# Hybrid decoder layer on eight cores: three chunks in the prelude, tiles 0 and 1 in quarters, other tiles without add trees, fewer ones-matmuls

**Profiler page.** How to read it: one execution, slowest core, us unless ns; L and a number is a source line. 1 busy time by engine, 2 the same in 40 slices (tenths; PEclk the granted TensorE clock), 3 DMA queues, 4 the chain that set the end, 5 groups by cost and what they waited for, 6 DMA issues and landing times.

```text
span 1701.9 us, 27347 instructions; the slowest of 8 cores (1694.3 to 1701.9 us)
## 1 busy us (share of the span) xinstructions
PE 1594.0 (94%) x8400; PEld 765.2 (45%) x8400; DVE 1212.4 (71%) x3493; ACT 632.8 (37%) x845; POOL 363.9 (21%) x507
## 2 busy tenths in 40 slices
PE   2788989999998999799999999999999999999995
PEld 0334434555455556444444444444444444444442
DVE  6457779889766458645358987777876777777877
ACT  3766555455451224244364420144002420054212
POOL 5000007666300024745500000000000000000100
PEclk9899999999999999999999999999999999999998
DMA  9856335556672635376634555555555555555835
GB/s 155 161 92 99 52 69 97 110 121 127 127 122 50 124 82 125 55 121 198 105 58 77 88 87 86 89 88 85 91 89 88 89 86 90 87 88 87 135 65 198
DMA packets 48635, 171.91 MB, mean 101 GB/s; under 512 B 6320, under 2 KB 8816, under 8 KB 43376
## 3 DMA queue, kind: packets, MB, share of 16 engines
q0 software_dynamic: 30000, 125.78, 45.4%
q1 hardware_dynamic: 18496, 44.39, 8.6%
HBM read 278.32 MB, written 17.60 MB: 174 GB/s over the span
## 4 chain that ended last, share of the span: by engine, by line
PE 78%; DMA 6%; DVE 6%; POOL 4%; issue 2%; ACT 2%; SPq 1%; DVEq 0%; POOLq 0%; ACTq 0%
PE PA L1031 21%; PE PB L1031 20%; PE PA L724 18%; PE PA L925 4%; PE PA L766 3%; PE PA L730 3%; DMA arena<-w_hist 3%; DMA arena<-rowt 2%; PE PA L899 1%; PE PB L652 1%; DMA arena<-slabs 1%; POOL arena L549 1%; PE PB L925 1%; POOL arena L551 1%; DVE arena L1399 1%
## 5 line engine op out<-in xcount | busy, mean ns | idle before, releaser
L1031 PE MATMUL PA<-arena 128*128 128x512 bf16 x1792 | 394.3, 379 | 1.9 <-DVE arena L1915 1.2
L724 PE MATMUL PA<-arena 128*128 128x512 bf16 x1728 | 393.5, 382 | 0.5 <-ACT arena L1156 0.5
L1031 PE MATMUL PB<-arena 128*128 128x512 bf16 x1664 | 365.3, 379 | 2.2 <-DVE arena L1816 1.5
L1031 PEld LDWEIGHTS PA<-arena 128*128 128x128 bf16 x1792 | 175.1, 98 | 214.5 <-issue 5.0
L1560 DVE SCALAR_TENSOR_TENSOR arena<-PB,arena 128x128 bf16<-128x128 f32 x896 | 195.7, 284 | 87.0 <-PE PB L652 86.5
L1031 PEld LDWEIGHTS PB<-arena 128*128 128x128 bf16 x1664 | 162.7, 98 | 199.0 <-issue 3.2
L724 PEld LDWEIGHTS PA<-arena 128*128 128x128 bf16 x1728 | 165.4, 98 | 185.5 <-issue 6.1
L1915 DVE TENSOR_TENSOR arena<-arena,PA 128x512 f32<-128x512 f32 x184 | 119.3, 684 | 35.3 <-PE PA L1031 28.8
L1524 DVE TENSOR_TENSOR arena<-arena 128x2048 bf16<-128x2048 bf16 (+1 forms) x96 | 105.8, 1103 | 29.3 <-ACT arena L1141 21.8
L766 PE MATMUL PA<-arena 128*128 128x512 bf16 x512 | 117.4, 383 | 4.1 <-DVE arena L1582 4.1
L1330 ACT ACTIVATE arena<-PA 128x512 f32<-128x512 f32 x16 | 9.4, 585 | 290.8 <-PE PA L1031 290.8
(11 more groups left out here) (250 smaller groups left out, 1983.4 us busy)
## 6 DMA issues: line engine op xcount, KB each, us to landing
arena<-slabs POOLq DMA_DIRECT2D x146, 512.0 KB, 6.1
arena<-xp POOLq DMA_DIRECT2D x31, 1024.0 KB, 10.6
arena<-w_uv POOLq DMA_DIRECT2D x4, 2048.0 KB, 17.4
arena<-xT SPq DMA_DIRECT2D x16, 512.0 KB, 13.7
yT<-arena SPq DMA_DIRECT2D x32, 256.0 KB, 2.4
tab<-arena SPq DMA_DIRECT2D x8, 768.0 KB, 11.6
arena<-tab SPq DMA_DIRECT2D x8, 768.0 KB, 5.6
arena<-w_hist POOLq DMA_DIRECT2D x4, 1024.0 KB, 31.0
```

The costliest lines, as they stand in the source:

```text
L724: i = e.matmul(bank[2 * (k % 2) + h], lhsT=xr[n % 4][:, 2048 * cc + 128 * kk:2048 * cc + 128 * kk + 128], rhs=Wssm[:, kk, 512 * h:512 * h ...
L1031: o = e.matmul(bank_of(u, m), lhsT=w_[:, i, :], rhs=X[:, i, :], start=(first and i == 0), stop=(i == 7), skip_group_check=not first)
```

**Timings so far.**

| | us |
|---|---|
| median of three runs | 1905.31 |
| lowest, highest | 1704.66, 1978.61 |
| profiled execution, its own time | 1703.68 |
| its span, slowest core | 1701.9 |
| its spans, all cores | 1694.3 to 1701.9 |
| TensorE busy | 1594.0 (94%), 8400 matmuls |
| VectorE busy | 1212.4 (71%) |
| ScalarE busy | 632.8 (37%) |
| GpSimd busy | 363.9 (21%) |
| HBM read, over the span | 278.32 MB, 174 GB/s with the writes |

**Reference program.**

```
h = rmsnorm(x); z = h @ w_in            # 2048 -> 3 * 1024
a = gelu(S5(z_ssm)); a = a * sigmoid(a @ glu_w + glu_b)
b = gelu(u) * (causal 128x128 mix of layernorm(gelu(v)))
x = x + concat(rmsnorm(a), rmsnorm(b)) @ w_out
x = x + relu(rmsnorm(x) @ w_up)**2 @ w_down     # 2048 -> 8192 -> 2048
y = rmsnorm(x)
```

**Change tried.** Tiles 0 and 1 are loaded in quarters beside the weights, in a layout with a block's two chunks side by side, and chunks 0, 1 and 2 are built in one pass, block by block, chunk 2 in banks 4 and 5. Their squares are taken in quarters. `DIRECT` is now 1, 7, 8, 10, 11 and 12 in place of 6, 7 and 8. Three small loads (`perm`, `sgub`, `Dsh`) are issued behind the stores of `rowt`. The squares of the residual are taken 1,024 wide, and VectorE adds four tiles of them (`squares4`), later pairs (`squares2`), before a matmul with ones sums them; the second half of the last sums stays one matmul a piece. The cut diff leaves out renamed semaphores and counts, and the host's matching reorder of the tiles.

```diff
@@ -208,7 +208,7 @@
         tmpP = [A(68 + 2 * i, 512, F32) for i in range(4)]
-        sqh = [A(68 + i, 512) for i in range(2)]
+        sqn = [A(68 + 2 * i, 1024) for i in range(4)]
...
@@ -276,7 +276,14 @@
         NWT = 12
-        DIRECT = (6, 7, 8)
+        DIRECT = (1, 7, 8, 10, 11, 12)
+        KC = 3
+        def tile_count(n):
+            return 16 * (n // 4 + (n % 4 > 1))
+        def first_bank(k):
+            return 4 if k == 2 else 2 * (k % 2)
...
@@ -344,20 +351,20 @@
             e.dma_start(out=BH, in_=BH_d[:, :]).then_inc(s_BH, 16)
-            e.dma_start(out=perm[:], in_=perm_d[:, :]).then_inc(s_misc, 16)
-            e.dma_start(out=sgub[:], in_=sgub_d[:, :]).then_inc(s_misc, 16)
-            e.dma_start(out=Dsh[:], in_=Dsh_d[:, :]).then_inc(s_misc, 16)
...
             e.wait_ge(s_row, 32)
+            e.dma_start(out=perm[:], in_=perm_d[:, :]).then_inc(s_row, 16)
+            e.dma_start(out=sgub[:], in_=sgub_d[:, :]).then_inc(s_row, 16)
+            e.dma_start(out=Dsh[:], in_=Dsh_d[:, :]).then_inc(s_row, 16)
...
-            e.wait_ge(s_w[3], 32)
+            e.wait_ge(s_w[3], 16)
             for i in range(8):
@@ -421,12 +428,12 @@
         def pool(e):
-            e.dma_start(out=cstb[:], in_=cstb_d[:, :]).then_inc(s_cstb, 16)
-            by_k = lambda ap: ap.rearrange("p (c k f) -> p c k f", c=2, k=16)
             for j in range(4):
-                e.dma_start(out=by_k(xr[0])[:, :, 4 * j:4 * j + 4, :], in_=by_k(xp_d[0])[:, :, 4 * j:4 * j + 4, :]).then_inc(s_w[j], 16)
+                for n in range(2):
+                    e.dma_start(out=xr[n][:, 1024 * j:1024 * j + 1024], in_=xp_d[n, :, 1024 * j:1024 * j + 1024]).then_inc(s_x01[j], 16)
                 e.dma_start(out=Wssm[:, 4 * j:4 * j + 4, :], in_=wh_d[:, 4096 * j:4096 * j + 4096].rearrange("p (k c) -> p k c", k=4)).then_inc(s_w[j], 16)
+                if j == 0:
+                    e.dma_start(out=cstb[:], in_=cstb_d[:, :]).then_inc(s_cstb, 16)
             npc = Count()
@@ -443,7 +450,7 @@
-            for n in range(1, 4):
+            for n in range(2, 4):
                 piece(n)
@@ -619,13 +626,13 @@
                 e.wait_ge(s_sq, n + 1)
-                if n:
+                if n >= 2:
                     e.wait_ge(s_tree, tcount(n))
...
                     for kk in range(last):
-                        i = e.matmul(bank[7][:, 2 * (n % 2) + cc:2 * (n % 2) + cc + 1], lhsT=sqr[n % 2][:, 2048 * cc + 128 * kk:2048 * cc + 128 * kk + 128], rhs=ones_bf[:, 0:1], start=(kk == 0), stop=(kk == last - 1))
+                        i = e.matmul(bank[7][:, 2 * (n % 2) + cc:2 * (n % 2) + cc + 1], lhsT=sqr[n % 2][:, 256 * kk + 128 * cc:256 * kk + 128 * cc + 128], rhs=ones_bf[:, 0:1], start=(kk == 0), stop=(kk == last - 1))
                 i.then_inc(s_ssq, 1)
@@ -694,34 +701,38 @@
                 if cc == 0 and k < 56:
-                    if n:
-                        e.wait_ge(s_xr[n % 4], 16 * (n // 4 + (n % 4 > 0)))
+                    if n > 1:
+                        e.wait_ge(s_xr[n % 4], tile_count(n))
                 if k == 56:
                     e.wait_ge(s_xr[0], 112)
-                    e.wait_ge(s_xr[1], 128)
+                    e.wait_ge(s_xr[1], 112)
                     e.wait_ge(s_x3, 16)
-                if k >= 2:
+                if k > KC:
                     e.wait_ge(s_zt, k - 1)
+                elif k == KC:
+                    e.wait_ge(s_zt, 2)
                 v0, v1 = vplan(k)
...
                     for j in range(4):
-                        e.wait_ge(s_wsd, 4 * j + 4)
-                        for c2 in range(2):
-                            for h in range(2):
-                                for kk in range(4 * j, 4 * j + 4):
-                                    i = e.matmul(bank[2 * c2 + h], lhsT=xr[0][:, 2048 * c2 + 128 * kk:2048 * c2 + 128 * kk + 128],
+                        e.wait_ge(s_x01[j], 32)
+                        if j == 3:
+                            ssum(0)
+                            ssum(1)
+                        for kk in range(4 * j, 4 * j + 4):
+                            e.wait_ge(s_wsd, kk + 1)
+                            for c2 in range(KC):
+                                for h in range(2):
+                                    i = e.matmul(bank[first_bank(c2) + h], lhsT=xr[c2 // 2][:, 256 * kk + 128 * (c2 % 2):256 * kk + 128 * (c2 % 2) + 128],
                                                  rhs=Wssm[:, kk, 512 * h:512 * h + 512], start=(kk == 0), stop=(kk == 15))
-                            if j == 3:
-                                i.then_inc(s_z, 1)
-                        if j == 2:
-                            ssum(0)
-                if k < 2:
+                                if kk == 15:
+                                    i.then_inc(s_z, 1)
+                if k < KC:
                     continue
...
                         for kk in range(16):
-                            i = e.matmul(bank[2 * (k % 2) + h], lhsT=xr[n % 4][:, 2048 * cc + 128 * kk:2048 * cc + 128 * kk + 128],
+                            i = e.matmul(bank[2 * (k % 2) + h], lhsT=xr[n % 4][:, 256 * kk + 128 * cc:256 * kk + 128 * cc + 128],
                                          rhs=Wssm[:, kk, 512 * h:512 * h + 512], start=(kk == 0), stop=(kk == 15))
@@ -744,7 +755,7 @@
                             uwt(UB.index(k // 2))
-                if cc == 0 and n < 4:
+                if cc == 0 and 2 <= n < 4:
                     ssum(n)
@@ -926,10 +937,21 @@
-            def sums(j, start, stop, t):
-                e.wait_ge(s_sq2, j + 1)
-                e.matmul(bank[6 + t], lhsT=ones_bf[:], rhs=(sqh if j < 32 else sqf)[j % 2], start=start, stop=stop).then_inc(s_sum, 1)
+            def sum4(q):
+                e.wait_ge(s_qs, 3 * q + 3)
+                for t in range(2):
+                    e.matmul(bank[6 + t], lhsT=ones_bf[:], rhs=sqn[3][:, 512 * t:512 * t + 512], start=(q == 0), stop=(q == 3)).then_inc(s_sum, 1)
+            def sum2(p):
+                e.wait_ge(s_qs, 13 + p)
+                e.matmul(bank[6], lhsT=ones_bf[:], rhs=sqf[1], start=(p == 0), stop=(p == 7)).then_inc(s_sum, 1)
+            def sum1(r):
+                e.wait_ge(s_sq2, 33 + r)
+                e.matmul(bank[7], lhsT=ones_bf[:], rhs=sqf[r % 2], start=(r == 0), stop=(r == 15)).then_inc(s_sum, 1)
@@ -961,8 +983,8 @@
                 group(8 + j // 4, t, lambda k, j=j: slab16[8 + j // 4][:, (j // 2) % 2, k, :], msgu)
-                if j >= 2:
-                    sums(j - 2, j < 4, False, t)
+                if j in (11, 19, 27):
+                    sum4((j - 11) // 8)
@@ -1038,16 +1060,13 @@
                         if u == 0:
-                            for t in range(2):
-                                sums(30 + t, False, True, t)
+                            sum4(3)
                         for m_ in ms[:3]:
...
                     if u >= 57 and x == 3:
-                        j = 2 * (u - 57)
                         if u == 57:
                             e.wait_ge(s_ev, ps0(55) + 6)
-                        sums(32 + j, u == 57, False, 0)
-                        sums(33 + j, False, False, 0)
+                        sum2(u - 57)
                     weights(u, m)
...
@@ -1128,13 +1146,9 @@
                     e.wait_ge(s_x3, 16)
-                elif n == 0:
-                    for j in range(4):
-                        e.wait_ge(s_w[j], 32)
                 else:
-                    e.wait_ge(s_xr[n % 4], 16 * (n // 4 + (n % 4 > 0)))
-                if n >= 2:
-                    e.wait_ge(s_ssq, min(n - 1, 28))
+                    e.wait_ge(s_xr[n % 4], tile_count(n))
+                e.wait_ge(s_ssq, min(n - 1, 28))
                 if n >= 30:
@@ -1153,22 +1167,25 @@
                     e.wait_ge(s_pc, 2 * (16 - NWT))
-                e.activation(out=zt[sh % 2][:, :, c, :], in_=PA[:, 1024 * (k % 2):1024 * (k % 2) + 1024].rearrange("p (g h) -> p g h", g=64), func=AF.Identity,
+                src = PB[:, 0:1024] if k == 2 else PA[:, 1024 * (k % 2):1024 * (k % 2) + 1024]
+                e.activation(out=zt[sh % 2][:, :, c, :], in_=src.rearrange("p (g h) -> p g h", g=64), func=AF.Identity,
                              scale=rc[:, n % 2, cc:cc + 1] if k < 56 else rcx[:, k - 56:k - 55]).then_inc(s_zt, 1)
             def wscale(j):
-                e.wait_ge(s_w[j], 32)
+                e.wait_ge(s_w[j], 16)
                 for k in range(4 * j, 4 * j + 4):
...
             e.wait_ge(s_cols, 16)
-            wscale(0)
-            wscale(1)
-            wscale(2)
-            square(0)
-            wscale(3)
+            for j in range(4):
+                e.wait_ge(s_x01[j], 32)
+                for n in range(2):
+                    i_ = e.activation(out=sqr[n][:, 1024 * j:1024 * j + 1024], in_=xr[n][:, 1024 * j:1024 * j + 1024], func=AF.Square)
+                    if j == 3:
+                        i_.then_inc(s_sq, 1)
+                wscale(j)
```

(113 more changed lines are left out.)

**Effect.** Change in run time: +0.35%.

The changed kernel takes 1.0035 of the time before (95% interval 1.0025 to 1.0045): about 6 us slower. The forecast was 6.5 us faster, 1698 us. Both lie within 2%; the sign is the other one.

A forecast was written before the change was run, and what follows sets the result against it. TensorE was taken to set the pace everywhere but at the start, where it waits on weights, rows and VectorE. Terms +3 - 2.5 - 7 gave -6.5 us from 1704.7 us, so 1698 us; range 1686 to 1709.

The forecast's parts named there:

- Start: Prelude and first tiles: chunk 2's 7.07 us leaves the stream but becomes idle time; later rows and slow TensorE add: +3 us.
- 2 us were put down for later rows: Start: tile 1 delays the last weights and the issue of the rows; only part reaches the rows, estimated 2 us.
- up to 2 us: Start: the longer pause may leave TensorE slow for 16 matmuls, 5.72 us against 3.5 us.
- History: Tiles 10, 11, 12 lose trees, 6 gains one: TensorE +1.5 us, 4 us back from VectorE's stall; -2.5 us.
- just where its longest stall, 5.9 us, sits: History, tiles 10 to 12: VectorE is freed of nearly 3 us a tile at this stall; 4 us counted back.
- Fewer ones-matmuls: MLP and before it: ones-matmuls fall from 32 to 8 and 16 to 8; 32 fewer at 0.22 us, -7 us.
- fit into its gaps: MLP and before it: the added VectorE sums fit into VectorE's gaps; no cost was counted.
- The strongest way to the other side: Rows land 7 us later, the pause costs 2 us more, tile 6's tree takes the history's gain: 1707 us, slower.

**Why the prediction was wrong.**

The measured time is 1.0035 of before (1.0025 to 1.0045), 6 us slower; forecast were 6.5 us less, 1698 us. The main cause of the slower time is the add tree on VectorE that the change gives to tile 6, which costs 6.1 us in the traces and 6.8 us in the times. With tile 6 alone summed by TensorE again the kernel takes 0.9995 of before (0.9985 to 1.0005). The late start is the second cause, 5 us; the stages behind give about 6 us back in the traces.

- Start, forecast +3 us: +4.9 us on the median core. The mechanism was right: the third chunk in the prelude frees 7 us of TensorE, and that becomes idle time, because tile 2's tree stands on VectorE behind angle sets that wait for loaded rows. TensorE stood for 15.3 us there, against 3.2. The size was off: 2 us were put down for later rows, and the last row landed 3.5 us later on the median core (4.0 on the slowest), of which later weights explain 1.4 us. The slow clock behind the pause, "up to 2 us", came in full (5.60 us for 16 matmuls against 3.61).
- What the forecast did not see is that ScalarE is held by the same rows. With the trees of tiles 2 and 3 moved ahead on VectorE alone the pause of 15 us only moved (1.0019); with ScalarE's trigonometry moved back as well the kernel took 0.9956 of before (0.9941 to 0.9970).
- History, forecast -2.5 us: +4.8 us between the sums of tiles 5 and 13 (median of the cores' own stretches). This is the step that failed. It said that one tile "gains" a tree and counted only its saving on TensorE, 0.75 us; the tree as a danger stood in the sentence on the other side, and there only as what "takes the history's gain". Measured, that tree costs 6.1 us from tile 5's sum to tile 6's, on each of the eight cores (17.1 to 23.2 us). It waits for a square that ScalarE makes late, VectorE's reads of the V blocks wait behind it, TensorE stands for 4.6 us and then works 16 matmuls in 5.67 us. That VectorE idles there does not make room for work: it idles because it waits.
- Also in the history: trees taken from tiles 10, 11 and 12 were to give back 4 us of a 5.9 us stall, "just where its longest stall, 5.9 us, sits". That was misread. The 5.9 us stall ends at 516 us, behind the sum of the last tile, and is 5.9 us in every kernel. The one beside these trees was 4.0 to 6.0 us long on the eight cores before and 3.5 to 6.1 after. It ends with angle rows that VectorE's last table releases: SyncE asks for them in 16 loads until 250.9 us, VectorE makes the angle set at 254.1 us, and only then come its reads; none of these left with the trees. With the three trees put back beside a direct tile 6 that wait was 5.3 us on the median core against 4.6 without them, and the times, 1.0006 and 0.9995, do not separate.
- Fewer ones-matmuls, forecast -7 us at 0.22 us each: -2.9 us in the projection and -2.3 us in the MLP on the median core of one execution each; this part alone on the kernel before is worth 0.9988 (0.9977 to 0.9998), 2 us. The price of a matmul was near: with the sums of four tiles taken two groups later, the projection took 87.2 us against 93.3 before, 6.1 us for 24 matmuls less. But the four waits for VectorE's adds, 3.3 us in all, were not in the sum ("fit into its gaps"). With those sums two groups later the changed kernel fell to 1.0013, 3.7 us less.
- The strongest way to the other side, 1707 us, had the rows 7 us late, the slow clock behind the pause, and tile 6's tree taking the history's gain. It is nearest to what happened, but the rows were 4 us late and the tree did more than take a gain, so that its number came close is in part luck.

On the idle time of VectorE: the Trainium skill, "Perfetto Trace Analysis", section "Tensor Engine Instruction (MATMUL, LD_WEIGHTS)", calls ScalarE, VectorE and GpSimd "strict FIFO". The traces agree: reads whose input was ready at 138 us began at 144.6 us, right behind the tree that waited.

What stays open: some cores lose 6 to 8 us more than others between tile 13 and the MLP, in the kernel before too (first MLP matmul at 889 to 897 us), and which cores these are changes from run to run. That was not followed up, and it makes the later stages of single executions hard to compare: in the traces of the changed kernel they give back about 6 us, while the fewer ones-matmuls alone gave 2 us in the times. Open too are the 2 us of the late rows that later weights do not explain, and what the new order of the start gives without the third chunk or together with a direct tile 6.

**What to carry to other kernels.**

Work put on an engine with idle time is priced by what it waits for and by what stands behind it in that engine's order, not by its duration: a 3 us tree in a 15.7 us gap cost 6 us. Before taking work off the busiest engine at a place where it will only wait, list every engine that queues behind the load which ends that wait; here two did, moving the work on one gained 3 us and on both 13 us. A sum that only has to be ready at the end of a stage can be taken some groups later: here that gave 3.7 us and cost nothing. A wait is placed by its time, not by its length: the longest one in a list of waits stood 270 us away from the trees that were to shorten it.

**What the runs showed of the hardware.**

A pause of TensorE can cost more than its length, and the length alone does not say so. After 15.3 us idle, 16 matmuls of 128x512 took 5.60 us, and after 4.6 us 5.67 us, where 3.61 is usual (5.4 to 6.5 and 5.3 to 6.1 us on the eight cores); after 1.8 us they took 3.61 (4.26 at most). After the pause of 3.3 us behind the second angle sets they took 4.9 to 6.5 us on the eight cores of both kernels. But after one as long, 3.2 us in front of tile 2's sum in the kernel before (3.1 to 3.5 us on three other cores), they took 3.61. Both pauses in the kernel before:

```profile
88.22 0.19 PE L628 MATMUL PB<-t_ones_bf,arena 128*128 128x1 bf16 x2 [3.20 <-DVE arena L1524]
88.36 3.61 PE L724 MATMUL PA<-arena 128*128 128x512 bf16 x16
...
169.41 0.59 PE L652 MATMUL PB<-arena 128*128 128x128 bf16 x4 [3.30 <-DVE arena L1504]
...
170.69 5.95 PE L724 MATMUL PA<-arena 128*128 128x512 bf16 x16
```

And the issue of a load has no fixed price: the same six row loads of 256 KB took SyncE 3.0 to 3.4 us on the eight cores of the kernel before, 3.0 to 5.9 in the changed one, and 2.8 to 9.1 in the kernel before with fewer ones-matmuls. The rows of the core with 5.9 us landed no later than those of the others.
